# A three-block transformer kernel: where the pairs of the modulation product are computed

**Profile.** How to read it: one execution, slowest core, us unless ns; L and a number is a source line. 1 busy time by engine, 2 the same in 40 slices (tenths; PEclk the granted TensorE clock), 3 DMA queues, 4 the chain that set the end, 5 groups by cost and what they waited for, 6 DMA issues and landing times.

```text
span 1505.9 us, 29490 instructions
## 1 busy us (share of the span) xinstructions
PE 1406.7 (93%) x11888; PEld 1358.6 (90%) x11888; DVE 995.1 (66%) x1293; ACT 600.8 (40%) x590; POOL 81.2 (5%) x107
## 2 busy tenths in 40 slices
PE   5979998999999989899999899999899988899997
PEld 4968888999999989799999899998898878899997
DVE  4574455678765776578876688776686345796654
ACT  3234222543434424454443443433334454544432
POOL 2020000000000100000000011100020000000000
PEclk9989989999999999999999999999899999999998
DMA  5633103456685542355577488897383343375672
GB/s 168 196 112 112 57 29 118 142 180 196 195 229 166 172 132 95 125 171 180 195 207 211 141 272 272 268 255 216 128 282 123 105 137 109 133 253 180 188 192 66
DMA packets 263065, 252.47 MB, mean 168 GB/s; under 512 B 4681, under 2 KB 250572, under 8 KB 262996
## 3 DMA queue, kind: packets, MB, share of 16 engines
q1 hardware_dynamic: 251808, 212.37, 45.7%
q0 software_dynamic: 10992, 39.06, 7.6%
q10 hardware_dynamic: 196, 0.06, 0.0%
HBM read 250.42 MB, written 1.05 MB: 167 GB/s over the span
## 4 chain that ended last, share of the span: by engine, by line
PE 79%; DVE 9%; ACT 5%; issue 5%; DMA 1%; SPq 0%; DVEq 0%; ACTq 0%
PE ps L1922 65%; ACT w_hi L422 3%; DVE w_lo L960 3%; PE ps L1998 2%; PE ps L1946 2%; PE ps L2147 1%; DMA raw<-in_fox_w_in 1%; PE ps L2082 1%; DVE proj L980 1%; PE ps L2364 1%; PE ps L2132 1%; PE ps L2044 1%; PE ps L2126 1%; PE ps L2077 1%; DMA raw<-in_ffn_w_down 1%
## 5 line engine op out<-in xcount | busy, mean ns | idle before, releaser
L1922 PE MATMUL ps<-x_hi,w_hi 128*128 128x272 f32 (+2 forms) x2208 | 639.9, 290 | 12.7 <-DVE x_lo L1137 4.5
L1922 PE MATMUL ps<-x_hi,w_lo 128*128 128x272 f32 (+2 forms) x2208 | 630.9, 286 | 0.0
L1922 PE MATMUL ps<-x_lo,w_hi 128*128 128x272 f32 (+2 forms) x2208 | 630.6, 286 | 0.0
L960 DVE TENSOR_TENSOR w_lo<-raw,w_hi 128x2048 fp32r<-128x2048 f32 (+1 forms) x185 | 451.3, 2440 | 191.5 <-ACT w_hi L422 190.7
L422 ACT ACTIVATE w_hi<-raw 128x2048 fp32r<-128x2048 f32 (+1 forms) x185 | 374.4, 2024 | 413.8 <-PE ps L1922 380.9
L1922 PEld LDWEIGHTS ps<-x_hi,w_hi 128*128 128x128 f32 x2208 | 419.2, 190 | 19.9 <-issue 17.4
L1922 PEld LDWEIGHTS ps<-x_lo,w_hi 128*128 128x128 f32 x2208 | 419.4, 190 | 0.4
L1922 PEld LDWEIGHTS ps<-x_hi,w_lo 128*128 128x128 f32 x2208 | 419.3, 190 | 0.0
L1922 PE MATMUL ps<-g_hi,w_hi 128*128 128x256 f32 (+2 forms) x768 | 219.2, 285 | 8.6 <-DVE w_lo L960 3.2
L1922 PE MATMUL ps<-g_hi,w_lo 128*128 128x256 f32 (+2 forms) x768 | 217.8, 284 | 0.0
L1922 PE MATMUL ps<-g_lo,w_hi 128*128 128x256 f32 (+2 forms) x768 | 217.3, 283 | 0.0
(11 more groups left out here) (319 smaller groups left out, 1316.5 us busy)
## 6 DMA issues: line engine op xcount, KB each, us to landing
raw<-in_ffn_w_gate SPq DMA_DIRECT2D x44, 1024.0 KB, 5.2
raw<-in_ffn_w_up SPq DMA_DIRECT2D x44, 1024.0 KB, 5.2
raw<-in_ffn_w_down SPq DMA_DIRECT2D x32, 1408.0 KB, 6.9
v_tok<-in_w_ada POOLq DMA_DIRECT2D x72, 512.0 KB, 4.3
raw<-in_w_in SPq DMA_DIRECT2D x20, 1024.0 KB, 5.2
raw<-in_fox_w_in SPq DMA_DIRECT2D x16, 1024.0 KB, 5.6
raw<-in_hgrn_w_in SPq DMA_DIRECT2D x16, 1024.0 KB, 5.4
raw<-in_fox_w_out SPq DMA_DIRECT2D x4, 1024.0 KB, 5.0
```

The lines of the kernel that those rows point to most:

```text
L960: V.tensor_tensor(w_lo[s][:, 0:size], raw[s][:, 0:size], w_hi[s][:, 0:size].bitcast(F32), ALU.subtract).then_inc(lo_ready, 1)
L1922: ins = T_.matmul(dst, w[:, kt, m * P:(m + 1) * P], x[:, kt, 0:T], start=(kt == 0 and i == 0), stop=(kt == kts - 1 and i == 2))
```

**Old kernel.**

- time, median of 3 runs: 1509.13 us (1507.81 to 1513.39)
- profiled execution, its own time: 1507.81 us
- span of the profile: 1505.9 us
- TensorE matmuls busy: 1406.7 us (93%)
- VectorE busy: 995.1 us (66%)
- ScalarE busy: 600.8 us (40%)
- GpSimd busy: 81.2 us (5%)
- chain that ended last: PE 79%, DVE 9%, ACT 5%, issue 5%

**Reference program.**

```python
def conv_ffn(h, norm_g, w_gate, w_up, conv_w, conv_b, w_down):
    xn = rms_norm(h, norm_g)
    a = causal_dwconv3(xn @ w_gate, conv_w, conv_b)
    return (silu(a) * (xn @ w_up)) @ w_down

def second_block(x, c, w_ada, b_ada, ...):
    h = x
    mod = (silu(c) @ w_ada + b_ada).reshape(b, 3, 3, 1024)
    def sublayer(h, i, fn, resid_w):
        shift, scale, gate = mod[:, i, 0], mod[:, i, 1], mod[:, i, 2]
        u = rms_norm(h, norm_pre[i]) * (1.0 + scale) + shift
        return h + resid_w * gate * rms_norm(fn(u), norm_post[i])
    h = sublayer(h, 0, swiglu1, 0.5)
    h = sublayer(h, 1, token_mixer, 1.0)
    return sublayer(h, 2, swiglu2, 0.5)
```

**Patch.** It changes where the 36 modulation pairs lie. By stage, before and after: fox_in 2 and 0, ffn0_up 1 and 3, ffn1_up 0 and 2, glu1_down 3 and 2, mix_in 5 and 4; fox_out 1, ffn0_down 3, the first segment of hgrn_in 2, hgrn_out 1, ffn1_down 3, glu1_up 11 and glu2_up 4 stay. silu(c) is computed later, by a sigmoid on ScalarE and a product on GpSimd, where it was an exponential on ScalarE and three operations on VectorE. The early copy and addition of the first four modulation columns go away, the sums lie in columns 0 to 71 of bank 5, and TensorE's wait for `f_neg` stands ahead of the second segment of fox_in where it stood in `head_sums`. The reads of finished modulation columns are also moved, to ahead of the last unit pair of a stage.

```diff
--- before.py
+++ after.py
@@ -166,9 +166,8 @@
     UNIT_SIZE = [g["size"] for g in GEMMS.values() for _ in range(g["units"])]
 
 
-    ADA = {"fox_in": (0, 1, 2), "fox_out": (2, 0, 1), "ffn0_up": (3, 5, 1), "ffn0_down": (4, 0, 3), "hgrn_f": (7, 0, 2), "hgrn_q": (9, 0, 0), "hgrn_out": (9, 0, 1),
-           "ffn1_down": (10, 0, 3), "glu1_up": (13, 0, 11), "glu1_down": (24, 0, 3), "mix_in": (27, 0, 5), "glu2_up": (32, 0, 4)}
-    ADA_COL = 288
+    ADA = {"fox_out": (0, 0, 1), "ffn0_up": (1, 4, 3), "ffn0_down": (4, 0, 3), "hgrn_in": (7, 0, 2), "hgrn_out": (9, 0, 1),
+           "ffn1_up": (10, 5, 2), "ffn1_down": (12, 0, 3), "glu1_up": (15, 0, 11), "glu1_down": (26, 0, 2), "mix_in": (28, 0, 4), "glu2_up": (32, 0, 4)}
     ADA_CHAIN = 6
     SQ_ADDED = {"ffn1_down": 0, "glu1_down": KD, "mix_out": 2 * KD, "glu2_down": 2 * KD + 2}
     TILE_SQ = {"ffn1_down": 0, "glu1_down": KD, "mix_out": 2 * KD, "glu2_down": 2 * KD + KD // 2}
@@ -544,8 +543,6 @@
             for g in range(4):
                 act.wait_ge(x_scaled, g + 1)
                 nc.scalar.activation(x_hi[:, 2 * g:2 * g + 2, :], xn[:, 2 * g:2 * g + 2, :], ACT.Copy).then_inc(x_hi_ready, 1)
-            act.wait_ge(vec_ready, 1)
-            nc.scalar.activation(c_silu, vecs("c_2", 0, KD), ACT.Exp, scale=-1.0).then_inc(c_gate, 1)
             gemm("fox_in", k=0)
 
             act.wait_ge(f_neg, 1)
@@ -582,6 +579,7 @@
                 evacuated(act, u)
             gemm("fox_in", head_norms, k=1, per=2)
             act.preload_act_table_set(SIGMOID)
+            nc.scalar.activation(c_silu, vecs("c_2", 0, KD), ACT.Sigmoid).then_inc(c_gate, 1)
 
             def v_out(base):
 
@@ -983,7 +981,7 @@
                         ada_steps.done(ins)
                 ins.then_inc(ada_mult, 1)
 
-            def gemm(name, evac=None, k=None, per=0, late=False, defer=False, ada=None, before_last=None, unroll_last=False):
+            def gemm(name, evac=None, k=None, per=0, late=False, defer=False, ada=None, before_last=None):
                 g = GEMMS[name]
                 first, ada_it, ada_pairs = ADA[ada] if ada else (0, 0, 0)
                 for i, (at, s) in enumerate(g["segs"]):
@@ -991,7 +989,7 @@
                         continue
                     pairs = s[5]
                     last = at + 2 * pairs == g["first"] + g["units"]
-                    peel = unroll_last or before_last is not None or last and (defer or at + 2 * pairs >= N_UNITS or UNIT_SIZE[at + 2 * pairs] != g["size"])
+                    peel = before_last is not None or last and (defer or at + 2 * pairs >= N_UNITS or UNIT_SIZE[at + 2 * pairs] != g["size"])
 
                     def body(it, size, ahead=False, defer=False, ada=False):
                         pair = it + at // 2
@@ -1043,7 +1041,7 @@
             def read_modulation(n, a, b):
 
                 dve.wait_ge(ada_done, b + 2)
-                V.tensor_tensor(mod[:, a:b], ps[:, 5, ADA_COL + a:ADA_COL + b], cols[:, 3, a:b], ALU.add).then_inc(mod_read, 1)
+                V.tensor_tensor(mod[:, a:b], ps[:, 5, a:b], cols[:, 3, a:b], ALU.add).then_inc(mod_read, 1)
                 dve.wait_ge(mod_read, n)
 
             def pre_gain(i):
@@ -1055,9 +1053,9 @@
                                        in1=vecs("norm_post_2", 8 * i, KD), op0=ALU.mult, op1=ALU.mult).then_inc(mod_set, 1)
 
             def modulation_post0():
-                read_modulation(3, 18, 26)
+                read_modulation(2, 18, 24)
                 post_gain(0)
-                dve.wait_ge(mod_set, 3)
+                dve.wait_ge(mod_set, 2)
 
             def residual(width, t0=0):
 
@@ -1170,16 +1168,7 @@
 
             dve.wait_ge(vec_ready, 1)
             scale_x(0, 0, h, L, lambda k: vec("fox_norm", k))
-            dve.wait_ge(c_gate, 1)
-            steps.done(V.tensor_scalar(c_silu, c_silu, 1.0, None, ALU.add))
-            steps.wait()
-            steps.done(V.reciprocal(c_silu, c_silu))
-            steps.wait()
-            V.tensor_tensor(c_silu, c_silu, vecs("c_2", 0, KD), ALU.mult).then_inc(c_ready, 1)
-            dve.wait_ge(c_ready, 1)
-            gemm("fox_in", copy_out(lambda it, s: proj1[:, bass.ds(it * 4 + 2 * s, 2), :], L), k=0, ada="fox_in")
-            dve.wait_ge(ada_done, 4 + 2)
-            V.tensor_copy(mod[:, 0:4], ps[:, 5, ADA_COL:ADA_COL + 4]).then_inc(mod_read, 1)
+            gemm("fox_in", copy_out(lambda it, s: proj1[:, bass.ds(it * 4 + 2 * s, 2), :], L), k=0)
             dve.wait_ge(f_done, 1)
             FH = F_ROWS
             steps.done(V.tensor_scalar(f_tmp[0:FH, 0, :], ps[0:FH, 5, 0:L], b_f[0:FH, :], None, ALU.add))
@@ -1206,8 +1195,6 @@
                 dve.wait_ge(vec_turned, r + 1)
                 V.tensor_copy(cols[:, r, 0:VEC_ROWS[r]], ps[:, VEC_BANK[r], 0:VEC_ROWS[r]]).then_inc(vec_ready, 1)
             dve.wait_ge(vec_ready, 4)
-            dve.wait_ge(mod_read, 1)
-            V.tensor_tensor(mod[:, 0:4], mod[:, 0:4], cols[:, 3, 0:4], ALU.add).then_inc(mod_set, 1)
             for i in range(2):
                 V.tensor_scalar(qk_gain[:, i:i + 1], cols[:, 0, Q_GAIN_ROW:Q_GAIN_ROW + 1], Q_SCALE, None, ALU.mult)
                 V.tensor_copy(qk_gain[:, 2 + i:3 + i], cols[:, 0, K_GAIN_ROW:K_GAIN_ROW + 1])
@@ -1322,6 +1309,7 @@
             fox_lo(PAIRS - 1)
             dve.wait_ge(lam_spread, 1)
             V.tensor_scalar(neg_lam, ps[:, 7, 0:1], -1.0, None, ALU.mult).then_inc(lam_read, 1)
+            dve.wait_ge(c_ready, 1)
             gemm("fox_out", residual(2), defer=True, ada="fox_out")
 
             def clear_sum(name):
@@ -1379,7 +1367,7 @@
 
                 steps.done(V.memset(pad_a[:, :, 0:2], 0.0))
                 steps.wait()
-                gemm(f"ffn{l}_up", evac, per=2, late=True, ada=None if l else "ffn0_up")
+                gemm(f"ffn{l}_up", evac, per=2, late=True, ada=f"ffn{l}_up", before_last=modulation_post0 if l else None)
                 if l:
                     clear_sum("ffn1_down")
                 gemm(f"ffn{l}_down", h_and_squares if l else residual(1), defer=True, ada=f"ffn{l}_down")
@@ -1393,22 +1381,20 @@
             def out_from(tile0):
                 return normed_out(lambda it, s: proj1[:, bass.ds(it * 4 + (tile0 + 2 * s), 2), :])
 
-            gemm("hgrn_in", out_from(0), k=0, late=True, ada="hgrn_f")
+            gemm("hgrn_in", out_from(0), k=0, late=True, ada="hgrn_in")
 
             dve.wait_ge(gates_done, 4)
             for k in range(KD):
                 steps.done(V.tensor_scalar(f_all[:, k, :], kk[:, k, :], one_lb[:, k:k + 1], lb[:, k:k + 1], ALU.mult, ALU.add))
             steps.wait()
             V.tensor_scalar(kk, f_all, -1.0, 1.0, ALU.mult, ALU.add).then_inc(f_ready, 1)
-            q_normed = out_from(8)
-
             def modulation_0():
-                read_modulation(2, 4, 18)
+                read_modulation(1, 0, 18)
                 pre_gain(0)
-                dve.wait_ge(mod_set, 2)
+                dve.wait_ge(mod_set, 1)
                 V.memset(lam_tmp[:, 0:1], 0.0).then_inc(mod_ready, 1)
 
-            gemm("hgrn_in", q_normed, k=1, before_last=modulation_0)
+            gemm("hgrn_in", out_from(8), k=1, before_last=modulation_0)
             g_pair, v_pair = (GEMMS["hgrn_in"]["segs"][i][0] // 2 for i in (2, 3))
             both = ps[:, 4:8, :].rearrange("p b (h c) -> p (b h) c", h=2)
 
@@ -1602,26 +1588,26 @@
                 late_lo_pair(3)
 
             def modulation_1():
-                read_modulation(4, 26, 54)
+                read_modulation(3, 24, 56)
                 pre_gain(1)
                 post_gain(1)
-                dve.wait_ge(mod_set, 5)
+                dve.wait_ge(mod_set, 4)
                 V.memset(lam_tmp[:, 0:1], 0.0).then_inc(mod_ready, 1)
 
             def modulation_2():
-                read_modulation(5, 54, 64)
+                read_modulation(4, 56, 64)
                 pre_gain(2)
                 last = mod[:, 48:56].unsqueeze(2).to_broadcast([P, KD, 2])
                 V.tensor_copy(x_hi[:, :, SEQ:SEQ + 2], last).then_inc(shift_split, 1)
                 dve.wait_ge(shift_split, 1)
                 V.tensor_tensor(x_lo[:, :, SEQ:SEQ + 2], last, x_hi[:, :, SEQ:SEQ + 2].bitcast(F32), ALU.subtract).then_inc(shift_set, 1)
+                dve.wait_ge(mod_set, 5)
+                V.memset(lam_tmp[:, 0:1], 0.0).then_inc(mod_ready, 1)
+
+            def modulation_3():
+                read_modulation(5, 64, 72)
+                post_gain(2)
                 dve.wait_ge(mod_set, 6)
-                V.memset(lam_tmp[:, 0:1], 0.0).then_inc(mod_ready, 1)
-
-            def modulation_3():
-                read_modulation(6, 64, 72)
-                post_gain(2)
-                dve.wait_ge(mod_set, 7)
 
             def glu1():
                 def evac(it, s, pair):
@@ -1637,7 +1623,7 @@
 
                 gemm("glu1_up", evac, ada="glu1_up")
                 clear_sum("glu1_down")
-                gemm("glu1_down", gained_tile(0, "glu1_down"), defer=True, ada="glu1_down")
```

(56 more changed lines are left out.)

**Forecast.** The prediction took TensorE, 93% busy, as the bound, lengthened wherever it waits for VectorE's w_lo splits. Its terms summed as 1509.1 + 5.6 + 5.1 - 3.5 = 1516.3, so about 1516.5 us, range 1509.5 to 1521.

**Effect.** Run time went up by 0.51%.

The kernel after the change took 1517.13 us (median of 20 runs, 1511.8 to 1528.17), the kernel before, beside it, 1510.13 us (1507.71 to 1514.98). The ratio is 1.0051, 95% interval 1.0035 to 1.0067: slower by 7.7 us (5.3 to 10.1).

What follows compares the result with a forecast made beforehand.

Steps and rivals of the forecast that it cites:

- the first costs 0.8 us, the next ones 2.8 each: In ffn0_up, one modulation pair cost TensorE a 0.8 us wait; a second and third in a row about 2.8 each: +5.6 us.
- In ffn1_up 1.8 and 3.3 us, 5.1 in all: In ffn1_up, the first added modulation pair should cost about 1.8 us and the second 3.3: +5.1 us.
- The pairs taken out of glu1_down and mix_in give nothing back: In glu1_down and mix_in, the modulation pairs taken out were seen to cost nothing there; no gain was counted.
- gain 3.5 us: At fox_in's head sums, removing VectorE's held addition (7.14 us), behind which TensorE sat 10.3 us idle, was taken as -3.5 us.
- Whether the small one-input operations would be held as well: At fox_in's head sums: if the tiny copies are not held, sums start about 5 us earlier; if held, little is won.
- the following w_lo split, which waits for GpSimd's product, takes back part of the gain: In fox_in after the head sums: the next w_lo split still waits for GpSimd's product, limiting the 5 us earlier start.
- The new wait for f_neg idles TensorE some 5 us once more: Ahead of fox_in's second segment: the moved wait for f_neg makes TensorE idle some 5 us once more.
- the three terms: Whole kernel: ffn0_up +5.6 us, ffn1_up +5.1 us and the front at fox_in's head sums -3.5 us.

**Why the prediction was right.**

The prediction was 1516.5 us, 7.4 us more than the 1509.1 us before; the kernel took 1517.13 us, 0.51% (0.35 to 0.67) more than before. The main cause is shown: the change puts two more modulation pairs into each conv-FFN up stage, and their products stand in VectorE's queue ahead of w_lo splits that TensorE waits for. By the starts of the same splits in both timelines the added pairs cost 5.9 us in the first FFN and 6.2 in the second; 1.8 of these 12.1 us are TensorE's own sums for four more pairs (0.45 us each), and the same sums are gone from the stages that the pairs left. With all the loads and sums left in place but two products instead of eight for each of those five pairs, the kernel took 1504.27 us, a ratio to the kernel before of 0.9957 against the change's 1.0051, and the two FFN stretches gave back 6.0 and 5.1 us. Against this loss stands a gain of 6.1 us ahead of the first FFN.

Point by point:

- *A pair with modulation work stretches a unit pair from 12.1 to 14.8 us; the first costs 0.8 us, the next ones 2.8 each.* Right, the first a little cheap: after the change three in a row take 14.97 us each, and ffn0_up loses 5.9 us against 5.6 predicted. The first costs 1.4 us, of which 0.45 are TensorE's sums, since the splits are about 1.3 us ahead of what TensorE needs (the lead). That the lead makes the first cheap was tested: with the same pairs two plain pairs apart ffn0_up loses 3.0 us, and with both FFN stages spread the kernel's ratio falls from 1.0051 to 1.0012.
- *In ffn1_up 1.8 and 3.3 us, 5.1 in all.* Too small: 6.2 us. Each of the two pairs stretches its unit pair by 3.4 us, about the 3.3 predicted, but the lead that is taken off once was 0.6 us and not 1.5. Why it is smaller there was not tested; with 258 columns in place of 272 a w_lo split comes every 5.7 us instead of 6.05. A pair standing alone cost 2.5 us there.
- *The pairs taken out of glu1_down and mix_in give nothing back.* Nearly right. With its pair each stage also loses TensorE's sums of 0.45 us. In mix_in this shows: between the same two splits the kernel before takes 71.81 us (1075.63 to 1147.44) and the change 71.41 (1084.18 to 1155.59). In glu1_down no gain shows.
- *At the front VectorE was held 7.14 us in a 128x4 addition beside GpSimd's product of 7.44 us, and the change takes it off the path; gain 3.5 us.* The mechanism is right, the size was not: the front gained 6.1 us. The kernel before with nothing but this addition moved behind GpSimd's product took 1505.12 us, ratio 0.9956, and gained 6.4 us in this stretch. Whether the small one-input operations would be held as well was left open; they took 0.14 to 0.15 us beside GpSimd. The step that failed is the next one, that the following w_lo split, which waits for GpSimd's product, takes back part of the gain. The split does come as late as before (start 104.19 us, before 103.81), but TensorE needs it only at 108.83 us, and runs without a gap from 90.09 us until then. So TensorE's idle time fell by 4.9 us, from 10.3 to 5.4. The other 1.2 us are TensorE's busy time, 63.50 us before and 62.31 after, in the stretch from one split earlier to fox_in's last (the kernel before, then the change):

```profile
79.62:155.77 76.15, 63.50 (x445) 59.71 (x444) 44.57 (x55) 30.76 (x26) 7.63 (x2) 0.89 0.33 100
80.44:150.45 70.01, 62.31 (x441) 59.28 (x440) 43.97 (x54) 30.87 (x27) 7.84 (x3) 0.93 0.38 112
```

- *The slow clock behind idle time* was there in both kernels. Before, it follows the 10.3 us of idle time:

```profile
90.00:100.60 10.60, 0.40 (x4) 0.18 (x2) 10.39 (x16) 2.89 (x2) 7.63 (x2) 0.71 0.27 88
100.60:104.00 3.40, 3.29 (x7) 2.50 (x8) 3.14 (x13) 0.00 (x0) 0.00 (x0) 0.50 0.00 0
```

  In the second row the clock stands at its 1.2 GHz level, and some 2 us are lost. After the change the clock is low behind the 5.4 us of idle time, and 3.0 us are lost there: 48 matmuls take 9.02 us, and the next 48 take 6.05. The change wins 1.5 us back behind TensorE's next wait, in the first 3 us of work there (the kernel before, then the change):

```profile
142.00:145.00 3.00, 2.56 (x12) 2.59 (x12) 0.30 (x1) 0.00 (x0) 0.00 (x0) 0.55 0.84 282
138.20:141.20 3.00, 2.58 (x22) 2.47 (x24) 0.27 (x1) 0.00 (x0) 0.00 (x0) 0.90 0.92 309
```

  Why the clock was higher there is not shown. It goes with the place of the wait for f_neg: the last two splits of fox_in lie 15.46 to 15.47 us apart in the traces of the three kernels with the wait ahead of the segment, and 16.95 to 17.02 in those of the three with it at the head sums.
- *The new wait for f_neg idles TensorE some 5 us once more.* It shows as 5.4 us, and it is the only idle time of TensorE left around the head sums. With the wait put back where it was the ratio is 1.0038 against 1.0051, no difference that can be told, and the stretch from the head sums to the end of fox_in takes 63.6 us against 64.0. So the moved wait costs about 0.4 us: 1.9 us at first, and then 1.5 of them come back by the higher clock just described.

So the errors at the front (2.6 us too little gain) and in the second FFN (1.1 us too little loss) partly cancelled, and the three terms together came to 6.0 us where 7.2 were forecast. The profiled execution after the change lost 2.4 us more in other stages, for which the prediction has no term. That it came within 1 us of the measured time is in part luck. Among these 2.4 us are 0.8 us at the start of the kernel, which the three other traces with the same program there don't have (-0.5 to -0.1 us), and 1.0 us at the start of glu1_up. In the kernel with the pairs apart, which has the same program there, that 1.0 us is missing and the gap to before moves elsewhere (by -1.9 us at the start of mix_in), so no cause is claimed for these.

That a two-input addition is held while GpSimd reads and one-input operations are not is what the Trainium skill states in SBUF — State Buffer, Who interferes with whom: a VectorE instruction with two SBUF inputs contends with a GpSimd instruction that reads SBUF, one with at most one SBUF input outside the 2-port modes does not, and the later one blocks until the first is done. The trace agrees: 7.14 and 6.96 us for two inputs, 0.14 us for one; in which mode these small ones ran it does not show.

**What to carry to other kernels.**

Side work put on an engine that is 66% busy is free only while that engine's lead over the bottleneck lasts: measure the period of a unit with and without it (12.1 and 14.97 us here), take the lead off once (1.3 us in the first FFN, 0.6 in the second), and charge every further unit in a row the full difference; the same work spread out costs less. Look also for the part that runs on the bottleneck itself, 0.45 us a pair here. Ahead of a semaphore that the bottleneck waits for, look for tiny VectorE operations with two SBUF inputs that run beside a long GpSimd product; moving one of 128x4 elements behind it was worth 6.7 us. A long wait in the profile is not worth its length until the work behind it has been followed to the next fixed point: moving one to where it showed as 5.4 us cost 0.4 us.

**What the runs showed of the hardware that I had not expected.**

Idle time of TensorE went on costing after it ended. In the kernel before, TensorE's granted clock was 0.50, the 1.2 GHz level, in the 3.4 us behind its idle time, and the eight matmuls of the head sums took twice as long as the next eight:

```profile
100.71 3.96 PE L2044 MATMUL ps<-scratch,const_f_sb 128*128 128x272 f32 x8 [10.31 <-issue]
110.66 2.00 PE L2044 MATMUL ps<-scratch,const_f_sb 128*128 128x272 f32 x8
```

A shorter idle time did not make it cheaper: after the change 5.4 us of it were followed by 3.0 us lost, against some 2 us behind 10.3 us before. Over the 20 us around it, after the change, TensorE was busy 14.63 us (the kernel before 9.69):

```profile
84.00:104.00 20.00, 14.63 (x90) 14.19 (x89) 16.89 (x30) 8.79 (x8) 7.63 (x2) 0.83 0.37 106
```
